# A sum of gates and mask for each head, made by a transfer and GpSimd instead of matmuls

## The chip, the cores and the metric

The kernel runs on 8 cores of one Trainium2 chip. Every core runs the same program on its own share of the tokens. The metric is the device time in microseconds (us) of the slowest core. Five engines work side by side in a core and meet by semaphores: TensorE (PE in the profile), VectorE (DVE), ScalarE (ACT), GpSimd (POOL) and SyncE (SP, which here only issues transfers). Sixteen DMA engines move data between the device memory and the on-chip memory (SBUF); matmuls write to the accumulator banks (PSUM, `ps`).

## The reference

One inference step of a layer with two kinds of attention heads, then an MLP. The prompt has 1024 tokens behind 16 learned meta tokens (1040 keys), and eight more single tokens decode against a paged cache. Of the 16 heads, 0 to 7 are stick-breaking, 8 to 15 are forgetting heads. For a forgetting head:

```
def forgetting_attn(q, k, v, cq, ck, qpos, kpos, kvalid):
    s = einsum('bqhd,bkhd->bhqk', q, k) / sqrt(HEAD_DIM)
    s = s + (cq - ck)                     # C = cumsum(log forget gate), one row per head
    mask = (kpos <= qpos) & kvalid
    p = softmax(where(mask, s, NEG))
    return einsum('bhqk,bkhd->bqhd', p, v)
```

The part of the sum that belongs to the query is constant along a row and drops out of the softmax. What is left is one number per head and key, the same for all queries, and the causal mask, one number per query and key, the same for all heads. Around it: RMS norms, one combined projection to queries, keys, values and gates, the output projection, and `x += relu(h @ w_up)^2 @ w_down`.

## The kernel before

Each core has 128 of the prompt's queries and one decoded token, and computes the keys and values of all 1040 prompt tokens itself, 256 value columns or two heads of keys at a time, in three passes of high and low parts (lines 1212 to 1214). Tokens are laid out in reverse, so that sums over later positions run along the free axis.

The order is written out by hand. `FILL`, `BEFORE_SCORES` and `BEFORE_VALUES` list the jobs that TensorE does while the other engines work on a head: projections of later keys (`K`), values (`V`), squares for the key norm (`N`), the decoded token's sums (`dec_...`) and the output projection (`O`). A job writes one of two PSUM banks in turn, and cannot start until the one two jobs earlier has been emptied, by ScalarE (`V`, `N` and some others) or by VectorE (`K`, `q`, `O`, `dec_...`).

For head n, `scores(n)` writes 128 queries x 1044 keys to three PSUM banks, 348 columns in each (four columns are padding). A forgetting head adds two matmuls per bank of queries by keys (line 1365) and a third, the gate matmul, whose weights pick the head's row out of `decay` (line 1370). `decay` holds the running sums of the gates in rows 0 to 7 and what their rounding lost in rows 32 to 39; ScalarE writes the first (line 741), VectorE the second (line 1024), at about 56 us. Then VectorE adds the mask and takes the row's maximum in one instruction (`largest`, line 1050) and negates it (line 1053), ScalarE takes the exponential with the row's sum (`weights_of`, line 651), VectorE divides (`normalise`, lines 1059 and 1061), and TensorE turns the weights block by block (`turn`, line 1389), which ScalarE and VectorE copy out (lines 660, 665, 1070). After each second head `values` multiplies by the values (line 1410) and ScalarE moves the result (line 670). `scores(n+1)` stand ahead of the last block of `turn(n)`, and `largest(n+1)` waits for both.

GpSimd writes out keys (`keys_out`, line 512) and values (`values_out`, lines 516 and 518) and gathers the pages of the cache (`gather`, line 502), in an order fixed by the head number. SyncE streams the weights in; from 287 us on it prefetches tiles of the MLP (line 485).

After head 15 come the rest of the output projection (line 1512) and the MLP: 32 pairs of an up tile (16 matmuls in the profile, line 1700) and a down tile (6 matmuls, line 1708).

## Time and profile before

| | before |
|---|---|
| runs | 439.2, 440.29, 472.08 us; median 440.29 us |
| profiled execution | 439.99 us |
| its span, slowest core (core 1) | 438.3 us |
| spans of the eight cores | 434.9 to 438.3 us |
| TensorE busy | 425.3 us (97%) |
| VectorE busy | 296.8 us (68%) |
| ScalarE busy | 219.6 us (50%) |
| GpSimd busy | 50.4 us (12%) |
| data moved by DMA | 73.21 MB, mean 167 GB/s |

The span runs from the first to the last instruction of a core; the profiled execution's own time is 1.7 us longer. Matmuls are pipelined, so the durations of neighbours overlap and a busy TensorE is not one at its peak. The granted clock is the mean share of 2.4 GHz that TensorE had. A row of the timeline begins with the start and the duration in us; in brackets behind it stands how long the engine had been idle and what ended that.

### The profile page before, as it was taken

To read this page: it belongs to the slowest core of one execution; us is meant where nothing else is said; L and a number is where in the kernel's file an instruction comes from. 1 tells how busy PE (TensorE), PEld (TensorE's weight loads), DVE (VectorE), ACT (ScalarE), POOL (GpSimd) and SP (SyncE) were. 2 spreads that over 40 slices of the span, in tenths; PEclk is the share of its full clock that TensorE was granted. 3 is DMA by queue.
4 is the path that set the end of the run, shared out by engine and by line. 5 is a ranking of instruction groups with operands and counts; after the bars stand their busy time and mean duration, and the time that the engine had idled before them with its cause. 6 is when DMAs were issued, how large, how long until landed. Compare 5 with 4: busy or idle time off the path is not lost. (4 is left out here: it accounts for less than half of the span.)

```text
span 438.3 us, 7934 instructions; the slowest of 8 cores (434.9 to 438.3 us)
## 1 busy us (share of the span) xinstructions
PE 425.3 (97%) x3206; PEld 387.7 (88%) x3206; DVE 296.8 (68%) x441; ACT 219.6 (50%) x393; POOL 50.4 (12%) x63
## 2 busy tenths in 40 slices
PE   7999999999999999999999999988999999999997
PEld 6997999999989998988889979977788999999995
DVE  3895477676487585676443477647638988888885
ACT  4866353363263455376254146154238666666660
POOL 1035100000210310011001612500000000000000
PEclk9999999999999999999999999998999999999999
DMA  7964382610523292016201923687894899999701
GB/s 188 315 232 144 100 201 91 194 48 1 133 98 109 87 258 90 1 40 205 95 3 67 204 69 106 179 237 225 254 341 141 267 316 329 326 342 329 265 0 50
DMA packets 21046, 73.21 MB, mean 167 GB/s; under 512 B 3165, under 2 KB 3169, under 8 KB 21010
## 3 DMA queue, kind: packets, MB, share of 16 engines
q1 hardware_dynamic: 16018, 55.71, 40.4%
q0 software_dynamic: 4992, 16.99, 14.2%
q8 instruction: 26, 0.43, 0.4%
q14 instruction: 10, 0.08, 0.1%
HBM read 63.60 MB, written 9.09 MB: 166 GB/s over the span
## 5 line engine op out<-in xcount | busy, mean ns | idle before, releaser
L1212 PE MATMUL ps<-sb_w_hi,sb_h_hi 128*128 128x256 f32 (+3 forms) x240 | 68.5, 285 | 0.0
L1213 PE MATMUL ps<-sb_w_lo,sb_h_hi 128*128 128x256 f32 (+3 forms) x240 | 67.3, 281 | 0.0
L1214 PE MATMUL ps<-sb_w_hi,sb_h_lo 128*128 128x256 f32 (+3 forms) x240 | 67.2, 280 | 0.0
L1700 PEld LDWEIGHTS ps<-sb_h,sb_late 128*128 128x128 f32 x512 | 61.6, 191 | 3.0 <-issue 0.9
L1700 PE MATMUL ps<-sb_h,sb_late 128*128 128x129 f32 x512 | 62.3, 274 | 0.8 <-ACT sb_h L1603 0.8
L1212 PE MATMUL ps<-sb_h_hi,sb_w_hi 128*128 128x348 f32 (+1 forms) x192 | 62.5, 325 | 0.0
L1213 PE MATMUL ps<-sb_h_lo,sb_w_hi 128*128 128x348 f32 (+1 forms) x192 | 61.9, 322 | 0.0
L1214 PE MATMUL ps<-sb_h_hi,sb_w_lo 128*128 128x348 f32 (+1 forms) x192 | 61.7, 322 | 0.0
L1212 PEld LDWEIGHTS ps<-sb_w_hi,sb_h_hi 128*128 128x128 f32 (+1 forms) x240 | 42.2, 176 | 2.8 <-ACT sb_norm L614 1.6
L1213 PEld LDWEIGHTS ps<-sb_w_lo,sb_h_hi 128*128 128x128 f32 (+1 forms) x240 | 42.3, 176 | 0.6
L1214 PEld LDWEIGHTS ps<-sb_w_hi,sb_h_lo 128*128 128x128 f32 (+1 forms) x240 | 42.2, 176 | 0.6
L1593 ACT ACTIVATE sb_d_hi<-sb_late 128x1024 fp32r<-128x1024 f32 x32 | 33.8, 1056 | 12.8 <-PE ps L1708 12.8
L1638 DVE TENSOR_TENSOR sb_d_lo<-sb_late,sb_d_hi 128x1024 fp32r<-128x1024 f32 x32 | 39.1, 1224 | 0.9
L1667 DVE SCALAR_TENSOR_TENSOR sb_new_sum<-sb_late,sb_u,sb_new_sum 128x1024 f32<-128x1024 f32 x31 | 39.6, 1279 | 0.0
L1212 PEld LDWEIGHTS ps<-sb_h_hi,sb_w_hi 128*128 128x128 f32 x192 | 36.1, 188 | 1.1 <-issue 1.0
L1214 PEld LDWEIGHTS ps<-sb_h_hi,sb_w_lo 128*128 128x128 f32 x192 | 36.2, 188 | 0.0
L1213 PEld LDWEIGHTS ps<-sb_h_lo,sb_w_hi 128*128 128x128 f32 x192 | 36.2, 188 | 0.0
L889 DVE TENSOR_TENSOR sb_k<-ps,sb_rstd 128x348 f32<-128x348 f32 (+1 forms) x24 | 12.3, 512 | 20.0 <-PE ps L1214 14.0
L1365 PE MATMUL ps<-sb_ks,sb_qs 128*128 128x348 f32 x96 | 24.5, 357 | 0.0
L1389 PE MATMUL ps<-sb_ident,sb_w 64*128 64x64 f32 (+1 forms) x144 | 21.7, 269 | 1.3 <-DVE sb_w L1061 1.3
L1708 PE MATMUL ps<-sb_d_hi,sb_u_hi 128*128 128x512 f32 x64 | 22.5, 433 | 0.0
L766 ACT ACTIVATE sb_w<-sb_w 128x1040 f32<-128x1040 f32 x8 | 8.6, 1072 | 26.0 <-DVE sb_w L1095 26.0
(271 smaller groups left out, 787.3 us busy)
## 6 DMA issues: line engine op xcount, KB each, us to landing
sb_late<-w_late SPq DMA_DIRECT2D x64, 512.0 KB, 6.8
sb_raw<-w_first SPq DMA_DIRECT2D x22, 512.0 KB, 6.7
k_out<-sb_k POOLq DMA_DIRECT2D x8, 520.5 KB, 6.2
v_out<-sb_v POOLq DMA_DIRECT2D x4, 1024.0 KB, 6.2
sb_raw<-w_late SPq DMA_DIRECT2D x8, 512.0 KB, 4.9
sb_raw<-x_all SPq DMA_DIRECT2D x4, 521.0 KB, 8.7
sb_v<-x_all SPq DMA_DIRECT2D x4, 521.0 KB, 13.6
sb_cache<-w_v SPq DMA_DIRECT2D x2, 528.0 KB, 9.5
```

The costliest lines, as they stand in the source:

```text
L766: act.activation(b["w"][:, 0:TP], b["w"][:, 0:TP], ACT.Exp).then_inc(s["p_done"], 1)
L889: dve.tensor_tensor(b["k"][:, t0:t1], bank[:, 0:t1 - t0], b["rstd"][:, t0:t1], ALU.mult).then_inc(done, 1)
L1212: pe.matmul(out, hi[0], hi[1], start=start, stop=False, skip_group_check=True)
L1213: pe.matmul(out, hi[0], lo[1], start=False, stop=False, skip_group_check=True)
L1214: return pe.matmul(out, lo[0], hi[1], start=False, stop=stop, skip_group_check=True)
L1365: pe.matmul(z, b["qs"][:, n % 2, part, :], b["ks"][:, n % 2, t0:t1], start=(part == 0), stop=False)
L1389: last = pe.transpose(ps[0:keys, TURN_BANKS[r % 2], j * P + q0:(j + 1) * P], w[q0:, blk * P:blk * P + keys], b["ident"][q0:, q0:])
L1593: act.activation(d_hi[:, j % RING, :], tile("down", j), ACT.Copy).then_inc(d_high, 1)
L1638: dve.tensor_tensor(d_lo[:, j % RING, :], tile("down", j), f(d_hi[:, j % RING, :]), ALU.subtract).then_inc(low, 1)
L1667: dve.scalar_tensor_tensor(new_sum[:, :], tile("down", j), new, new_sum[:, :], ALU.mult, ALU.add).then_inc(low, 1)
L1700: last = pe.matmul(up_bank(j), tile("up", j)[:, k * P:(k + 1) * P], h2[:, k, :], start=(k == 0), stop=(k == KT - 1))
L1708: last = pe.matmul(ps[:, DOWN_BANKS[i], :], uu[:, j % RING, :], ww[:, j % RING, part_of], start=(j == 0 and uu is u_hi and ww is d_hi), st ...
```

## The change

The gate matmuls are gone, and with them `sel` and the split into high and low rows. VectorE scans the gates' sums straight into rows 0 to 7 of `decay`. GpSimd writes these eight rows of 1040 numbers to a buffer in device memory, `decay_rows`. For each forgetting head, one row of it is then read back to all 128 partitions: for head 8 by GpSimd, for heads 9 to 15 by a transfer that ScalarE issues behind an exponential (`fetch_bias`). GpSimd adds the mask to it in place (`add_mask`), and `largest` reads this sum where it read the mask. The sum lies in `decay`; for heads 13 and 15 it lies in a part of the value buffer that is free by then. `largest` waits for the addition.

```
@@ heads_pool
+        def add_mask(n):
+            place = bias_place(b, n)
+            if n == LAST:
+                pool.wait_ge(s["pv"], LAST - 1)
+                pool.wait_ge(s["v_out"][0], 64)
+                pool.memset(place[:, TP:], NEG)
+            if n > NH // 2:
+                pool.wait_ge(s["bias_in"][n % 2], 16 * ((n - NH // 2 + 1) // 2))
+            else:
+                pool.wait_ge(s["first_bias"], 16)
+            pool.tensor_tensor(place[:, 0:TP], place[:, 0:TP], b["mask_fox"][:, 0:TP], ALU.add).then_inc(s["biased"], 1)
...
-        pool.memset(f(b["decay"][:, :]), 0.0).then_inc(s["decay_zero"], 1)
...
+        pool.wait_ge(s["decay_sum"], 1)
+        pool.dma_start(d["decay_rows"], b["decay"][0:H_FOX, 0:TP]).then_inc(s["rows_out"], 16)
         values_out(0)
         keys_out(0)
         for n in range(NH):
+            if n == 2:
+                pool.wait_ge(s["rows_out"], 16)
+                pool.dma_start(bias_place(b, NH // 2)[:, 0:TP], d["decay_rows"][0].partition_broadcast(P)).then_inc(s["first_bias"], 16)
+                add_mask(NH // 2)
+            elif n in (8, 9):
+                add_mask(n + 1)
...
             if n in (3, 7, 11):
                 values_out(n // 4 + 1)
+            if 10 <= n < LAST:
+                add_mask(n + 1)
+            if n in (12, 13):
+                add_mask(n + 2)
@@ heads_scalar
+        def fetch_bias(n):
+            if n == LAST:
+                act.wait_ge(s["pv"], LAST - 1)
+                act.wait_ge(s["v_out"][0], 64)
+            act.dma_start(bias_place(b, n)[:, 0:TP], d["decay_rows"][n - NH // 2].partition_broadcast(P)).then_inc(s["bias_in"][n % 2], 16)
...
-        act.activation(b["decay"][0:H_FOX, 0:TP], b["a"][0:H_FOX, 0:TP], ACT.Copy).then_inc(s["decay_hi"], 1)
...
                 weights_of(n)
+                fetch_bias(n + 1)
+                if n == LAST - 1:
+                    fetch_bias(n + 2)
...
         weights_of(13)
+        fetch_bias(15)
         own_keys_high(7, 0)
@@ heads_vector
-        lf, total = second(b)[0:H_FOX, :], b["a"][0:H_FOX, 0:T]
+        lf, total = second(b)[0:H_FOX, :], b["decay"][0:H_FOX, 0:T]
...
-        dve.tensor_tensor(b["decay"][32:32 + H_FOX, 0:TP], total[:, 0:TP], f(b["decay"][0:H_FOX, 0:TP]), ALU.subtract
-                          ).then_inc(s["decay_lo"], 1)
...
-            dve.tensor_tensor_reduce(thirds(b["w"]), ps[:, 0:3, 0:THIRD], thirds(b["mask_fox"]), 1.0, NEG, ALU.add, ALU.max,
+            dve.wait_ge(s["biased"], n - 7)
+            dve.tensor_tensor_reduce(thirds(b["w"]), ps[:, 0:3, 0:THIRD], thirds(bias_place(b, n)), 1.0, NEG, ALU.add, ALU.max,
@@ heads_tensor, scores
-                else:
-                    g = n - NH // 2
-                    last = pe.matmul(z, b["sel"][:, g:g + 1].broadcast_to([P, P]), b["decay"][:, t0:t1],
-                                     start=False, stop=True)
```

GpSimd, from the key output of head 11 to its last transfer, before (`cache_v` gathers fetch values of the last pages, `cache_k` keys):

```order
L512 DMA k_out<-sb_k 128x1041 [waits k_done]
L516 DMA v_out<-sb_v 128x8x256 [waits act_empty]
L518 DMA v_out<-sb_v 17x256
L502 DMA sb_cache<-cache_v,sb_rows 128x512 [waits dec_k] x4
L502 DMA sb_a<-cache_v,sb_rows 128x512 [waits dec_k] x2
L512 DMA k_out<-sb_k 128x1041 [waits k_done]
```

and the same stretch now (line 526 is `add_mask`, line 510 `gather`, line 533 `keys_out`):

```order
L533 DMA k_out<-sb_k 128x1041 [waits k_done]
L537 DMA v_out<-sb_v 128x8x256 [waits act_empty]
L539 DMA v_out<-sb_v 17x256
L526 TENSOR_TENSOR sb_decay<-sb_decay,sb_mask_fox 128x1040 [waits bias_in0]
L510 DMA sb_cache<-cache_v,sb_rows 128x512 [waits dec_k] x3
L521 MEMSET sb_v 128x4 [waits v_out0,pv]
L526 TENSOR_TENSOR sb_v<-sb_v,sb_mask_fox 128x1040 [waits bias_in1]
L526 TENSOR_TENSOR sb_decay<-sb_decay,sb_mask_fox 128x1040 [waits bias_in0]
L510 DMA sb_cache<-cache_v,sb_rows 128x512 [waits dec_k]
L510 DMA sb_a<-cache_v,sb_rows 128x512 [waits dec_k] x2
L533 DMA k_out<-sb_k 128x1041 [waits k_done]
L526 TENSOR_TENSOR sb_v<-sb_v,sb_mask_fox 128x1040 [waits bias_in1]
```

The addition for head 12 stands behind the value output and ahead of three gathers, those for heads 13 and 14 between gathers, and that for head 15 is last, behind the last key output. The one for head 11 stands ahead of the two gathers into `sb_a` in the part not shown.

TensorE, the scores of head 15, before:

```order
L1365 MATMUL ps<-sb_ks,sb_qs 128x348 [waits qs_lo,decay_lo,ks_lo,mx]
L1365 MATMUL ps<-sb_ks,sb_qs 128x348
L1370 MATMUL ps<-sb_decay,sb_sel 128x348
L1365 MATMUL ps<-sb_ks,sb_qs 128x348 x2
L1370 MATMUL ps<-sb_decay,sb_sel 128x348
L1365 MATMUL ps<-sb_ks,sb_qs 128x348 x2
L1370 MATMUL ps<-sb_decay,sb_sel 128x348
L1389 MATMUL ps<-sb_ident,sb_w 16x128 [waits turn_act]
```

and now:

```order
L1422 MATMUL ps<-sb_ident,sb_w 128x128 x3
L1401 MATMUL ps<-sb_ks,sb_qs 128x348 [waits qs_lo,ks_lo,mx]
L1401 MATMUL ps<-sb_ks,sb_qs 128x348 x5
L1422 MATMUL ps<-sb_ident,sb_w 16x128 [waits turn_act]
L1376 MATMUL ps<-sb_cache,sb_dec_t 32x512 [waits cache_in0,dec_e,dve_empty]
```

Nine matmuls became six, and nothing else moved on TensorE.

## Rows read from the trace of the kernel before

**Rows 1.** The page: busy time of each engine; TensorE's busy tenths in 40 slices.
```profile
PE 425.3 (97%) x3206; PEld 387.7 (88%) x3206; DVE 296.8 (68%) x441; ACT 219.6 (50%) x393; POOL 50.4 (12%) x63
...
PE   7999999999999999999999999988999999999997
```

**Rows 2.** The chain of waits, its last TensorE piece: start, duration, line, instructions.
```profile
429.64 4.11 PE ps L1708 x18
```

**Rows 3.** All gate matmuls (shortest/median/longest ns); then the timeline in head 12's scores.
```profile
L1370 PE MATMUL ps<-sb_decay,sb_sel x24: 316/322/326, 201.8 to 309.6; 128*128 128x348 f32 x24
...
272.24 0.32 PE L1370 MATMUL ps<-sb_decay,sb_sel 128*128 128x348 f32 x1
272.40 0.48 PE L1365 MATMUL ps<-sb_ks,sb_qs 128*128 128x348 f32 x2
```

**Rows 4.** Timeline of SP's issues: the first six tiles of the MLP.
```profile
287.00 3.44 SPq L485 DMA_DIRECT2D sb_late<-w_late  x6
```

**Rows 5.** Timeline in head 9: ScalarE empties a bank; TensorE's weight load behind it.
```profile
223.77 0.47 ACT L607 ACTIVATE sb_v<-ps,sb_rcol 128x256 f32<-128x256 f32 x1
...
224.29 0.30 PEld L1274 LDWEIGHTS ps<-sb_norm,sb_blockones 128*128 128x128 f32 x2 [0.53 <-ACT sb_v L607]
```

**Rows 6.** Timeline of GpSimd; then all its gathers of one kind (ns as above).
```profile
1.63 0.29 POOL L410 TENSOR_SCALAR_AFFINE_SELECT sb_ident<-sb_ident 128x128 f32<-128x128 f32 x1 [0.16 <-POOL sb_later L407]
...
25.18 0.98 POOL L525 MEMSET sb_decay<- 128x1044 f32 x1
...
273.69 1.89 POOL L502 DMA_INDIRECT sb_cache<-cache_v,sb_rows  x1 [0.27 <-issue]
...
L502 POOL DMA_INDIRECT sb_cache<-cache_v,sb_rows x12: 946/973/1885, 148.9 to 282.3; - x12
```

**Rows 7.** Issue to landing: x tiles (page); gathers of 243 to 249 us; last key output.
```profile
sb_v<-x_all SPq DMA_DIRECT2D x4, 521.0 KB, 13.6
...
DMA to landing us min/median/max: 5.5/5.9/6.4
...
DMA to landing us min/median/max: 8.7/8.7/8.7
```

**Rows 8.** Timeline: exponential of head 10, maximum of head 11.
```profile
243.29 1.17 ACT L651 ACTIVATE sb_w<-sb_w,sb_nmx 128x1040 f32<-128x1040 f32 x1
...
257.67 1.25 DVE L1050 CUSTOM_DVE_ANT_0 sb_w<-ps,sb_mask_fox 128x1044 f32<-128x1044 f32 x1
```

**Rows 9.** Timeline of VectorE around the maximum of head 12.
```profile
273.44 1.24 DVE L947 TENSOR_TENSOR sb_ks<-sb_k,sb_ks 64x1042 fp32r<-64x1042 f32 x1
274.71 1.25 DVE L1050 CUSTOM_DVE_ANT_0 sb_w<-ps,sb_mask_fox 128x1044 f32<-128x1044 f32 x1
...
279.35 0.52 DVE L889 TENSOR_TENSOR sb_k<-ps,sb_rstd 128x348 f32<-128x348 f32 x1 [3.20 <-PE ps L1214]
```

**Rows 10.** Timeline of heads 13 to 15: maxima, TensorE's waits, head 13's accumulator read.
```profile
292.79 1.25 DVE L1050 CUSTOM_DVE_ANT_0 sb_w<-ps,sb_mask_fox 128x1044 f32<-128x1044 f32 x1 [3.30 <-PE ps L1389]
295.39 0.19 ACT L651 ACTIVATION_READ_ACCUMULATOR sb_w<-sb_w,sb_nmx 128x1 f32 x1
296.94 1.73 PE L1389 MATMUL ps<-sb_ident,sb_w 64*128 64x64 f32 x8 [1.30 <-DVE sb_w L1061]
303.07 1.25 DVE L1050 CUSTOM_DVE_ANT_0 sb_w<-ps,sb_mask_fox 128x1044 f32<-128x1044 f32 x1
307.17 0.36 PE L1320 MATMUL ps<-sb_dec_mx,sb_ones 128*128 128x8 f32 x2 [0.84 <-DVE sb_dec_mx L1187]
310.19 1.25 DVE L1050 CUSTOM_DVE_ANT_0 sb_w<-ps,sb_mask_fox 128x1044 f32<-128x1044 f32 x1 [0.88 <-PE ps L1389]
```

**Rows 11.** Windows (busy of five engines, clock, DMA) of cores 1 and 0; core 0's maxima.
```profile
297.00:299.00 2.00, 2.00 (x11) 1.88 (x12) 1.72 (x4) 1.93 (x4) 0.01 (x1) 0.50 0.98 293
...
297.00:299.00 2.00, 2.00 (x17) 1.81 (x18) 1.79 (x5) 1.93 (x4) 0.05 (x1) 1.00 1.01 305
...
L1050 DVE CUSTOM_DVE_ANT_0 sb_w<-ps,sb_mask_fox x8: 1245/1245/1246, 203.8 to 308.8; 128x1044 f32<-128x1044 f32 x8
```

More of the change, by code:

```diff
@@ L256, in cache_slot, with f, bias_place @@
     return b["a"][:, (slot - CACHE) * (D // 2):(slot - CACHE + 1) * (D // 2)]
+def f(ap):
+    return ap.bitcast(F32)
+def bias_place(b, n):
+    if n in (LAST, LAST + 2):
+        return b["v"][:, 0, :, :].rearrange("p j n -> p (j n)")[:, 0:TZ]
+    return b["decay"][:, :]
 def page_logs(b):
     return b["o"][0:PAGES, :, :].rearrange("p k t -> p (k t)")[:, 0:PAGE * H_FOX]
-def f(ap):
-    return ap.bitcast(F32)
 def flat(ap):
@@ L316, in attention_phase @@
         mask_sb=m.buf("mask_sb", TZ, dtype=BF16), mask_fox=m.buf("mask_fox", TZ, dtype=BF16),
-        decay=m.buf("decay", TZ, dtype=F32R), sel=m.buf("sel", H_FOX, dtype=F32R),
+        decay=m.buf("decay", TZ),
         a=m.buf("a", TZ), w=m.buf("w", TZ), turned=m.buf("turned", 2, NBLK, P), q=m.buf("q", PAIRS, NQ),
@@ L340, in attention_phase @@
     s |= {n: m.sem(n) for n in names}
+    s["bias_in"] = m.sems("bias_in", 2)
     constants(nc, d, b, s)
@@ L344, in attention_phase @@
         heads_pool(block, d, b, s)
-        heads_scalar(block, b, s)
+        heads_scalar(block, d, b, s)
         heads_vector(block, b, s)
@@ L428, in _ @@
             dve.memset(b["blockones"][:, :], 0.0).then_inc(s["copied"], 1)
-            dve.memset(f(b["sel"][:, :]), 0.0).then_inc(s["copied"], 1)
+            dve.memset(b["decay"][:, TP:], NEG).then_inc(s["copied"], 1)
             dve.memset(b["own_head"][:, :], 0.0).then_inc(s["copied"], 1)
@@ L568, in front_values, with heads_scalar @@
     return ps[:, FRONT_BANKS[blk], 0:GATED]
-def heads_scalar(block, b, s):
+def heads_scalar(block, d, b, s):
     ps, psf = b["ps"], b["psf"]
@@ L754, in _ @@
                 if n == 0:
-                    act.wait_ge(s["decay_lo"], 1)
+                    act.wait_ge(s["gate"], 1)
                 act.activation(thirds(b["a"]), ps[:, 0:3, 0:THIRD], ACT.Exp).then_inc(s["e_done"], 1)
@@ L1364, in scores @@
                 for part in range(2):
-                    pe.matmul(z, b["qs"][:, n % 2, part, :], b["ks"][:, n % 2, t0:t1], start=(part == 0), stop=False)
+                    last = pe.matmul(z, b["qs"][:, n % 2, part, :], b["ks"][:, n % 2, t0:t1], start=(part == 0),
+                                     stop=(fox and part == 1))
                 if not fox:
                     last = pe.matmul(z, b["identb"][:, :], b["mask_sb"][:, t0:t1], start=False, stop=True)
-                else:
-                    g = n - NH // 2
-                    last = pe.matmul(z, b["sel"][:, g:g + 1].broadcast_to([P, P]), b["decay"][:, t0:t1],
-                                     start=False, stop=True)
             last.then_inc(s["z"], 1)
@@ L1755, in build @@
     d |= {n: nc.dram_tensor(n, shape, F32, kind="ExternalOutput").ap() for n, shape in outputs.items()}
+    d["decay_rows"] = nc.dram_tensor("decay_rows", [H_FOX, TP], F32, kind="Internal").ap()
     decoder(nc, d)
```

11 lines of the change are left out of this document (2 added, 9 removed).

## The prediction

> **What bounds the kernel now.** The page comes first: TensorE is busy for 97% of the span, GpSimd for 12%, and in 40 equal slices of 11 us TensorE's digit is 9 nearly everywhere up to 280 us [rows 1]. The chain of waits, read backwards, ends in TensorE's last down products and is almost all TensorE from 334 us on [rows 2]; there the MLP runs without a gap, and nothing of the change touches it. So the change is worth what it moves the start of that stretch. Between 200 and 323 us (heads 8 to 15) I went through the timeline of each engine for the places where TensorE waits or is waited for: the bank that ScalarE empties late in heads 9 and 11 [rows 5], and the tail of heads 13 to 15, where TensorE runs out of other work and follows the chain scores, maximum, exponential, division, transpose [rows 10]. Heads 0 to 7 have TensorE busy throughout (digit 9 in slices 6 to 18) [rows 1], so what VectorE and ScalarE save near 55 us (one copy and one difference of 8 rows) is worth nothing: it lies beside the projections of that place.
>
> **What is removed.** 24 gate matmuls leave TensorE. Their own duration is 322 ns, but they are pipelined: from the start of one to the start of the next matmul is 0.16 us (272.24 to 272.40) [rows 3]. Three per head are 3 x 0.16 = 0.48 us, eight heads 3.84 us.
> In heads 8 to 12 TensorE is busy nearly throughout, so each 0.48 us moves everything behind it. Heads 9 and 11 hold a wait for ScalarE, whose start hangs on the maximum and through it on the end of the scores, so they keep their 0.48 us. The maxima of heads 13 and 15 waited for TensorE (3.30 and 0.88 us idle) and come 0.48 us earlier [rows 10]. The maximum of head 14 started at 303.07 without idle time, behind VectorE's own work, and TensorE waits for VectorE shortly after it (0.84 us at 307.17): there the 0.48 us becomes a longer wait and I count nothing. Sum: 7 x 0.48 = 3.36 us.
>
> **What is added on ScalarE.** Seven transfers are issued there, each behind the exponential of a head. The trace has no issue on ScalarE. The nearest row is SP's: six in 3.44 us, 0.57 us each [rows 4]. It lies between nothing (the sequencer issues while the exponential, 1.17 us [rows 8], still runs) and 0.57 us. It matters in heads 9 and 11, where the very next instruction empties the bank that TensorE waits for (0.53 us idle for it) [rows 5]. I take 0.2 us each, 0.4 us together, nearer to hidden; the ends are 0 and 1.14 us. In the other heads ScalarE idles behind it. In head 13 the issue stands ahead of the copies of the last keys; the cover is the 3 us until the scores of head 14, which TensorE does not reach before its own queued work.
>
> **What is added on GpSimd.** One addition of 128x1040 per head, and two small transfers early on (the rows out and head 8's row in), near 55 to 80 us, where GpSimd then idles until 112 us. The trace has no two-operand operation on GpSimd. Below: a pure write of 128x1044 took 0.98 us. A selection, which reads and writes 128 columns, took 0.29 us, so 1040 columns would be 8.1 x 0.29 = 2.4 us; with the second operand read apart, at most double, 4.7 us [rows 6]. I take 2.4 us, since that row reads and writes as the addition does. The Trainium skill (GPSIMD Engine Reference, Engine selection) speaks against the placement: elementwise work on two inputs belongs on VectorE, GpSimd being about twice as slow. No run here shows that yet; by it the addition would be about 2 x 1.25 us, and the sum stays as it is.
> What this delays is read head by head, with the sum due when the maximum starts:
> - Head 11: transfer issued behind the exponential, 243.29 + 1.17 = 244.5; maximum at 257.67 [rows 8]. The gathers issued from 243 to 249 us landed within 6.4 us [rows 7]; 244.5 + 6.4 + 2.4 = 253.3. Hidden, 4 us to spare. Heads 9 and 10 have more. The gathers that queue behind the addition move from 247 to 254 us and are used at 280 us.
> - Head 12: the addition stands behind the value output, so it starts about 273.5, where the next gather started before (273.69) [rows 6], and ends about 275.9; the maximum wanted to start at 274.71. It is late by 1.2 us (3.5 us with the long addition). Behind it VectorE waited 3.20 us for TensorE before 279.35 [rows 9], so TensorE sees nothing.
> - Heads 13 and 14: issued about 277.6 behind the late maximum, landed by about 285, added by 290. Due at 292.79 and 303.07. Hidden. The last three gathers and the last key output queue behind these two additions, 6 us later than before, and are used about 310 us.
> - Head 15: issued about 295.6 (the exponential's accumulator was read at 295.39), due at 310.19 - 0.48 = 309.7 [rows 10]. The key output issued at 296.12 in this loaded stretch took 8.7 us to land [rows 7]; 295.6 + 8.7 + 2.4 = 306.7. Three us to spare: the thinnest cover of all.
> The eight transfers write 4.3 MB more. Their price as a broadcast of one row is not shown; between 5.5 us (the fastest gather of rows 7) and 13.6 us (the median of the slowest loads) [rows 7] I take the 8.7 us of the neighbour in the same stretch.
>
> **The sum.** Profiled execution: 439.99 - 3.36 + 0.4 = 437.0 us. The median of the runs is 440.29, 0.3 above it, so I forecast 437.3 us.
>
> **Rivals.**
> - **The sum of head 15 comes late** (the other side). If the broadcast takes 13.6 us and the addition 4.7, it is ready at 295.6 + 13.6 + 4.7 = 313.9, against 309.7: VectorE and everything behind its queue stand 4.2 us, and the exponential, division and transposes of the last head come after it with little left to cover them. 437.3 + 4.2 = 441.5 us. The point where it decides: above 11.7 us of landing at 2.4 us of addition the gain begins to go, above 14.7 us (a lateness of 3 us) the kernel is slower than before. For it: SP's prefetch of six tiles begins at 287.00 and fills the DMA engines [rows 4]. Against it: the 8.7 us. 17%.
> - **VectorE and GpSimd hold each other up.** A gather's issue took 1.89 us at 273.69, while VectorE worked through its low key parts and the maximum from 273.44 on, where the shortest took 0.95 us: GpSimd is slower beside some VectorE work [rows 6, 9]. If the reverse holds, an addition of 2.4 us that falls between 304 and 308 us meets small two-operand operations and the division of head 14, which TensorE waits for; one meeting costs up to 2.4 us: 439.7 us. The Trainium skill (SBUF — State Buffer, Who interferes with whom) would make this the rule, an exclusive lock in which the later comer stands for the whole instruction. The long gather issue agrees in kind; nothing yet shows VectorE standing. 20%.
> - **The clock.** On the profiled core TensorE was at a mean of 0.50 (1.2 GHz) in 297 to 299 us, after it had idled 1.30 us before 296.94, while core 0 stayed at 1.00 (2.4 GHz) there [rows 10, 11]. The last maximum was at 310.19 on this core and at 308.8 on core 0 [rows 10, 11]: 1.4 us. If all cores escape the drop, 435.9 us: 10%. A second drop in the thinner tail would give 438.7 us, 6%.
> - **It does nothing.** If each head's end hung on VectorE as head 14's does, nothing of the 3.36 us would be left: 440.3 us. Against it, the idle time that VectorE spends waiting for TensorE in heads 13 and 15. 3%.
>
> **How the numbers follow.** My forecast, 437.3 us, has 44%. Low end: all eight heads gain and the clock does not drop, 440.29 - 3.84 - 1.4 = 435.0 us. High end: the late head 15, 441.5 us. About 2% of the timing is what a measurement of this kernel can tell from no change; that is 8.8 us, and no case here is that large for a gain. Slower by that much needs a broadcast that takes over 25 us, in several heads: 4%. Faster by 2%: 1%. Within: 95%.
>
> **What would show it.** After the change: TensorE with 24 matmuls fewer and scores of six; the maximum of head 15 some 3 us earlier than 310.19; GpSimd's additions near 2.4 us each; VectorE's maximum waiting for GpSimd in head 12 only, about a microsecond, with TensorE busy there. Wrong, if VectorE waits for GpSimd ahead of the last maximum, if the issue on ScalarE stands visibly between exponential and bank in heads 9 and 11, or if VectorE's own operations are longer beside the additions.

## The result: 1.4% slower, and the profile after

The changed kernel took 447.67 us in the median of ten runs (444.79 to 485.19), the kernel before 441.06 us on the same chip. The ratio is 1.0143, with an interval of 1.0106 to 1.018. Forecast were 437.3 us and a range of 435.0 to 441.5 us, so the time lies outside the range, on the other side. (In some executions one half of the chip ran at a lower clock and took longer; all ratios and mean spans below leave these executions, or that half, out, and no ratio stands where too few were left.) Later, on another chip, the changed kernel came out at 1.0118 (1.0079 to 1.0157). The profiled execution took 446.49 us, its slowest core (core 7) 444.7 us.

The page of the changed kernel, busy times and TensorE's busy tenths in slices of 11 us, to be held against [rows 1]:

```profile
PE 423.4 (95%) x3182; PEld 384.7 (86%) x3182; DVE 301.1 (68%) x438; ACT 218.5 (49%) x392; POOL 67.2 (15%) x73
...
PE   8998899999999999999999979997998999999997
```

The 24 matmuls are gone (3206 to 3182), and GpSimd has 17 us more. TensorE has new holes in the slices from 256, 300 and 334 us. This is the slowest core, number 7: it was already 4 us behind the mean of the others at head 8's scores (205.4 us), before the first head that the change touches, and 6 us behind at head 11's. Five places tell the story. All are from core 1 unless another is named.

**Head 10: the key output.** VectorE empties the first bank of head 12's keys only when the last key output has landed, since it overwrites what is read. First two rows of before, then two rows of the changed kernel (timeline: start, duration, then in brackets the idle time and what ended it):

```profile
248.99 0.52 DVE L889 TENSOR_TENSOR sb_k<-ps,sb_rstd 128x348 f32<-128x348 f32 x1 [5.79 <-DMA k_out<-sb_k]
...
254.55 0.46 PE L1257 MATMUL ps<-sb_o_part,sb_ones 128*128 128x129 f32 x2 [0.54 <-DVE sb_o_part L1141]
```

```profile
249.59 0.52 DVE L929 TENSOR_TENSOR sb_k<-ps,sb_rstd 128x348 f32<-128x348 f32 x1 [7.31 <-DMA k_out<-sb_k]
...
250.17 0.43 PE L1250 MATMUL ps<-sb_h_hi,sb_w_hi 128*128 128x346 f32 x1 [1.34 <-DVE sb_k L929]
```

VectorE waited 5.79 us there before the change as well. TensorE had enough work to bridge the wait itself, but 5 us later it waited 0.54 us for VectorE, which was still behind (0.34 to 0.89 us on six of the eight cores). Now VectorE waits 7.31 us and TensorE 1.34 us with it: the bank is free later than before, though head 10 had begun 0.9 us earlier. The prediction did not look at this wait at all.

**Head 10: the addition for head 11.** On cores 4, 5 and 7 GpSimd's addition falls beside a product of VectorE that takes 0.69 us on the other cores. Core 7, GpSimd, VectorE and TensorE:

```profile
254.46 2.37 POOL L526 TENSOR_TENSOR sb_decay<-sb_decay,sb_mask_fox 128x1040 f32<-128x1040 f32 x1 [4.08 <-DMA sb_decay<-decay_rows]
...
254.70 2.67 DVE L1156 TENSOR_TENSOR sb_cache<-sb_cache,sb_q_spread 128x512 f32<-128x512 f32 x1
...
260.91 0.46 PE L1295 MATMUL ps<-sb_o_part,sb_ones 128*128 128x129 f32 x2 [2.86 <-DVE sb_o_part L1179]
```

TensorE then waits 1.84 to 2.86 us on these three cores where the others wait at most 0.90 us, and the longest wait is on the slowest core: it is the hole at 256 us. The prediction had head 11's sum as hidden, since it looked only at when the sum is due.

**Head 12: VectorE stands beside GpSimd's addition.** VectorE's timeline, with GpSimd's row between; compare [rows 9]:

```profile
273.76 2.79 DVE L984 TENSOR_TENSOR sb_qs<-sb_q,sb_qs 64x128 fp32r<-64x128 f32 x2
...
273.88 2.18 POOL L526 TENSOR_TENSOR sb_decay<-sb_decay,sb_mask_fox 128x1040 f32<-128x1040 f32 x1
...
277.74 1.25 DVE L1088 CUSTOM_DVE_ANT_0 sb_w<-ps,sb_decay 128x1044 f32<-128x1044 f32 x1
```

Two operations that take 0.61 us together elsewhere took 2.79 us; the second was over 0.5 us after the addition. The maximum came 3.0 us later than before (2.2 us from this, the rest from a later start), and was covered as forecast (head 13's maximum at 292.62, against 292.79).

**Head 15: the sum is late.** ScalarE's issue (ACTq is its sequencer), GpSimd's addition and VectorE's maximum; compare [rows 10]:

```profile
294.20 0.33 ACTq L691 DMA_DIRECT2D sb_v<-decay_rows  x1
...
308.49 2.17 POOL L526 TENSOR_TENSOR sb_v<-sb_v,sb_mask_fox 128x1040 f32<-128x1040 f32 x1 [11.65 <-DMA sb_v<-decay_rows]
...
310.83 1.25 DVE L1088 CUSTOM_DVE_ANT_0 sb_w<-ps,sb_v 128x1044 f32<-128x1044 f32 x1 [1.60 <-POOL sb_v L526]
```

The transfer took 14.2 us to land, against 7.7 to 8.7 us for the two of heads 13 and 14. On six of the eight cores VectorE waited for GpSimd there, 1.60 to 3.88 us.

**The clock.** Windows of core 5 (busy us of five engines, the granted clock third from the end):

```profile
316.00:318.00 2.00, 1.02 (x8) 0.97 (x8) 1.20 (x4) 1.06 (x2) 0.00 (x0) 1.00 1.00 311
318.00:320.00 2.00, 1.70 (x8) 1.63 (x8) 1.00 (x6) 0.00 (x0) 0.00 (x0) 0.63 1.02 389
320.00:322.00 2.00, 2.00 (x12) 1.65 (x11) 0.29 (x2) 0.38 (x1) 0.00 (x0) 0.52 1.02 418
```

TensorE had been busy for only 1.02 of 2 us while it waited for VectorE, which stood before the late maximum. Then it had half its clock (1.2 GHz) for 3.4 us. Between 200 and 430 us, the profiled execution before had two such drops on all cores together; the changed kernel had eleven. The price can be read from cores of one execution, by the time from head 13's scores to head 15's:

```
heads 13 and 14 together     no drop in them                   one drop in them
before                       16.2 (cores 0, 2, 3, 4, 6, 7)     17.6 (cores 1, 5)
changed                      15.7 (cores 3, 5, 7)              17.1 to 17.2 (cores 0, 1, 4)
```

A drop costs the core that has it 1.4 to 1.5 us. Nine more of them on eight cores are up to 1.7 us in the mean, out of 3.0 us by which the cores' mean span grew in these two executions (436.9 to 439.9 us). Four of them, on cores 3, 4, 5 and 7, lie behind the late maximum and so belong to head 15's sum.

What hangs on what is best seen from the eight cores' mean time between the starts of successive heads' scores, worked out from the timelines of all cores (the first kernels below are the experiments of the next section):

```
head:                      8     9    10    11    12    13    14   15 to end
before                  17.7  19.8  16.9  16.1  18.8   8.5   8.1  130.0
changed                 17.7  19.4  17.8  16.2  18.7   8.4   8.2  131.8
changed, again (i1)     17.7  19.4  18.9  16.3  18.7   8.0   8.3  132.0
e1 no gates             17.7  19.3  17.6  16.0  18.3   8.1   8.2  129.9
e3 no transfers         17.7  19.3  16.9  16.0  22.8   9.9   9.9  129.7
e4 early sum of 15      17.7  19.4  18.1  16.1  18.6   8.7   9.2  129.9
g1 VectorE adds         17.7  20.0  16.5  17.1  18.3   8.3  10.1  131.1
h1 keys first           17.7  19.4  15.9  16.5  18.7   8.2   8.5  131.8
h2 before, keys first   17.7  19.8  17.3  16.1  18.8   8.5   8.1  130.0
h3 combined             17.7  19.5  15.6  16.3  18.7   7.8   8.2  132.3
j1 combined, later      17.7  19.4  15.6  16.4  18.7   7.8   8.3  130.4
j2 hybrid, cores 0-3    17.7  19.3  15.6  16.0  18.3   8.2   8.0  130.0
```

From head 0's scores to head 8's nearly every core of every kernel takes 139.4 us (core 7 of the changed kernel 1.9 us more). Head 0's scores start between 60.8 and 62.4 us before and between 60.4 and 64.1 us now, as the first loads arrive. A row of the table is one execution, and head 10 differs between two of the same order of work: 16.9 us before and 17.5 us in i3, which is the same kernel up to there; 17.8 to 18.9 us in five executions of the changed order (changed, i1, e4, g2, g4).

### The profile page after: what moved, and what is told of

Its sections match the earlier page's. It is cut to its first block and busy times, and to the rows that moved or that the text cites. A ratio compares the mean times of both kernels' runs of the same rounds, so it can differ in the third digit from the quotient of the medians.

```text
span 444.7 us, 7892 instructions; the slowest of 8 cores (437.4 to 444.7 us)
## 1 busy us (share of the span) xinstructions
PE 423.4 (95%) x3182; PEld 384.7 (86%) x3182; DVE 301.1 (68%) x438; ACT 218.5 (49%) x392; POOL 67.2 (15%) x73
## 5 line engine op out<-in xcount | busy, mean ns | idle before, releaser
L929 DVE TENSOR_TENSOR sb_k<-ps,sb_rstd 128x348 f32<-128x348 f32 (+1 forms) x24 | 12.2, 510 | 20.3 <-PE ps L1252 19.6
L669 ACT ACTIVATE sb_ks<-sb_k 64x1042 fp32r<-64x1042 f32 x16 | 17.2, 1074 | 12.6 <-DVE sb_k L929 7.5
```

The source lines that it names most:

```text
L669: act.activation(b["ks"][at, h, 0:T], b["k"][at, :], ACT.Copy).then_inc(s["ks_hi"], 1)
L929: dve.tensor_tensor(b["k"][:, t0:t1], bank[:, 0:t1 - t0], b["rstd"][:, t0:t1], ALU.mult).then_inc(done, 1)
```

## The experiments

My theory after the result had four parts: the late sum of head 15, VectorE held up by the additions, the transfers' traffic, and a removal worth less than 3.36 us. The rival to each was that one of the others did it all. Where a ratio would be too coarse I give the mean span of the cores over all runs of a kernel; for the kernel before it is 437.7 to 438.6 us.

**e1: what the removal is worth.**

```
                 for part in range(2):
-                    pe.matmul(..., start=(part == 0), stop=False)
+                    pe.matmul(..., start=(part == 0), stop=(fox and part == 1))
-                else:                      # the gate matmul, with nothing in its place
-                    last = pe.matmul(z, b["sel"]..., b["decay"][:, t0:t1], start=False, stop=True)
```

> The kernel before without the 24 gate matmuls and with nothing in their place (the forget gates are left out of heads 8 to 15). If the removal is worth what I forecast, 3.4 us, the ratio is 0.992. Rival, lost cover: the gate matmuls also covered ScalarE's copy that the last block's transposes wait for, so TensorE waits about 0.3 to 0.5 us there in most heads, and the ratio is 0.996 to 0.999. Rival, clock: the thinner stretches of heads 13 to 15 bring further drops of the granted clock of 1.7 us each on most cores, ratio 1.000 or above.

Measured: 0.9952 (0.9902 to 1.0002), cores in the mean 1.9 us shorter (436.7 against 438.6). So the removal brings a little over half of what I counted, even with nothing in its place. The rows tell where it stays. On cores without a drop of the clock, heads 9, 12, 13 and 15 are 0.45 to 0.50 us shorter each (head 13 7.70 against 8.18 us, head 15 to the end 129.5 against 130.0 us), heads 8 and 11 0.05 and 0.13 us, head 14 not at all. Head 10 is 0.7 us longer in this execution. And TensorE, which now idles more, had six drops of the clock on five cores instead of two: that is what hides the gain of heads 13 to 15 in the table's means. Four heads at 0.48 us are 1.9 us.

**g3: the same 0.48 us added instead.**

```
+                    pe.matmul(z, b["sel"]..., b["decay"][:, t0:t1], start=False, stop=False)
                     last = pe.matmul(z, b["sel"]..., b["decay"][:, t0:t1], start=False, stop=True)
```

> The kernel before with each of the 24 gate matmuls issued twice (the gates of heads 8 to 15 count double). It asks what 0.48 us of TensorE per head is worth when it is added. If TensorE is the bound in all eight heads, 3.8 us more: ratio 1.009. If only heads 8 and 9 and 11 to 13 carry it, since head 10 hangs on the key output and heads 14 and 15 on VectorE, 2 to 2.5 us: 1.005. Taking them away gave 2.1 us (0.9952).

Measured: 1.0028 (0.995 to 1.0105); the cores' mean span is the sharper measure, 3.0 us longer. On cores without a drop of the clock heads 8, 9, 11, 12, 13 and 15 grow by 0.47 to 0.51 us each, head 10 by 0.1 us and head 14 not at all. The price is not the same in both directions: in heads 8 and 11 what is added pushes everything, and what is taken away uncovers the next wait. In head 8 that is a copy by ScalarE, which the last block of head 7's transposes waits for. After the change, the weight load of that block (core 1):

```profile
202.47 0.09 PEld L1422 LDWEIGHTS ps<-sb_ident,sb_w 128*16 128x16 f32 x1 [0.56 <-ACT sb_turned L699]
```

**e2: additions of one column.**

```
-            pool.tensor_tensor(place[:, 0:TP], place[:, 0:TP], b["mask_fox"][:, 0:TP], ALU.add)
+            pool.tensor_tensor(place[:, 0:1], place[:, 0:1], b["mask_fox"][:, 0:1], ALU.add)
```

> The changed kernel with all transfers and waits, but GpSimd's addition cut from 1040 columns to 1 for every head (the mask is left out of heads 8 to 15). If the additions hold VectorE up (lock), the long maximum work of head 12 goes from 2.8 us back to 0.6 us and the ratio falls from 1.014 to 1.006 or below. If the transfers are the cost (late landing of head 15's row, slower key output in head 10), GpSimd still gives head 15's sum late, 2.2 us earlier than in the changed kernel, and the ratio is 1.008 to 1.012.

Measured: 1.0048 (0.9998 to 1.0098); the stretch from head 15 to the end is still 131.4 us, and two cores still waited for GpSimd at the last maximum (1.82 and 1.96 us), because the row itself lands late. Two cores also waited for a weight tile of the output projection (2.94 and 1.81 us), which h3 will show again, and head 10 is as long as in the changed kernel (17.9 us) without any long operation of VectorE. The additions' length carries part of the loss, the transfers another.

**e3: additions without transfers.**

```
-            act.dma_start(bias_place(b, n)[:, 0:TP], d["decay_rows"][...].partition_broadcast(P))
...
-                pool.wait_ge(s["bias_in"][n % 2], ...)
+                pool.wait_ge(s["p_raw"], ...)      # the exponential of the head before
```

> The changed kernel without the seven transfers issued by ScalarE (the additions run on what is in the buffer, so the gates are wrong in heads 9 to 15); each addition waits for the exponential of the head before instead. If the transfers carry the loss (head 15's landing, head 10's key output), the ratio is 0.993 to 0.999. If the additions on GpSimd carry it, it stays at 1.008 or above. Nothing else differs from the changed kernel.

Measured: 1.0124 (1.0078 to 1.017), against what I expected of the transfers. The kernel was not the clean cut I meant it to be: without a landing to wait for, the additions of heads 13 and 14 start at 280.8 us, on top of VectorE's work, and head 12's stretch grows from 18.7 to 22.8 us. That makes it the clearest view of the lock. VectorE and GpSimd (core 1):

```profile
280.93 2.58 DVE L1099 TENSOR_SCALAR sb_w<-sb_w,sb_rden 128x1040 f32<-128x1040 f32 x1
283.44 2.66 DVE L1156 TENSOR_TENSOR sb_cache<-sb_cache,sb_q_spread 128x512 f32<-128x512 f32 x1
...
280.77 2.18 POOL L526 TENSOR_TENSOR sb_v<-sb_v,sb_mask_fox 128x1040 f32<-128x1040 f32 x1 [0.72 <-issue]
282.91 2.63 POOL L526 TENSOR_TENSOR sb_decay<-sb_decay,sb_mask_fox 128x1040 f32<-128x1040 f32 x1
```

The division normally takes 0.76 us and the product 0.68 us. Both last until the addition beside them is over, plus their own time; the second addition took 2.63 instead of 2.18 us, as the division ran first. The Trainium skill (SBUF — State Buffer, Who interferes with whom) states just this: whoever comes first holds the shared ports for the whole instruction. The trace agrees here. Where both start within 0.12 us of each other, as in head 12 above (273.76 and 273.88 us), VectorE stood although its row starts first: the rows are too coarse to tell who came first there.

**e4: head 15's sum earlier.** The last key factors (`rstd`) are not read after head 12's keys, so the sum of head 15 can lie there.

```
+    if n == LAST + 2:
+        return b["rstd"][:, :]
...                                      # in head 12, behind the squares of the last keys
+                    fetch_bias(15)
...
-        fetch_bias(15)                    # behind the exponential of head 13
```

> The changed kernel with a buffer of its own for head 15's sum (the root-mean-square factors of the keys, no longer read once the last keys are scaled), so that its transfer is issued about 288 us instead of 294 us. If head 15's late sum is the main loss, VectorE no longer waits for GpSimd ahead of the last maximum and the ratio falls from 1.014 to about 1.006. If the wait goes but the ratio stays at 1.012 or above, the loss lies in the clock drops or in contention. If the transfer is slowed wherever it stands, it lands after 302 us and part of the wait stays.

Measured: 1.0084 (1.0035 to 1.0132). The wait at the last maximum is gone on all eight cores and the last stretch is back at 129.9 us, but heads 13 and 14 together got 1.4 us longer: the addition now meets the low query parts of head 14, which wait for its end. Core 4:

```profile
296.25 2.41 DVE L991 TENSOR_TENSOR sb_qs<-sb_q,sb_qs 64x128 fp32r<-64x128 f32 x1
...
296.32 2.19 POOL L531 TENSOR_TENSOR sb_rstd<-sb_rstd,sb_mask_fox 128x1040 f32<-128x1040 f32 x1
```

**g1: VectorE adds itself** (on e4's kernel, the additions of heads 9 to 15 just before each maximum).

```
-                add_mask(n + 1)                               # GpSimd
+                dve.tensor_tensor(place[:, 0:TP], place[:, 0:TP], b["mask_fox"][:, 0:TP], ALU.add)
```

> The changed kernel with head 15's own buffer, and with the additions of heads 9 to 15 made by VectorE just before each maximum instead of by GpSimd (1.23 us each by the nearest row, the low key part). If the loss is that GpSimd's additions hold VectorE up and come late, VectorE's long quarter-microsecond operations (2.2 to 2.8 us beside an addition) are gone and the ratio is 0.998 to 1.003, in spite of 1.2 us more on VectorE in head 14. If the transfers themselves are the loss, it stays at 1.008 or above. If VectorE's own time in the tail decides, it costs 1.2 us in heads 14 and 15 each: 1.006 to 1.010.

The cores took 441.2 us in the mean, 3.5 us more than before. Of the three cases it is the last, in more heads than I had named: VectorE does the addition in 1.24 us, and most of these 1.2 us stand on the path in heads 9 (20.0 us), 11 (17.1), 14 (10.1) and 15 (131.1). The work is not hidden on either engine. (The Trainium skill, GPSIMD Engine Reference, Engine selection, has GpSimd about twice as slow for two inputs. The runs show 2.17 against 1.24 us, 1.75 times.)

**g2: no sum for head 15.**

```
-    if n in (LAST, LAST + 2):
+    if n == LAST:
...                                      # and no transfer and addition of head 15
+            dve.wait_ge(s["biased"], min(n, 14) - 7)
```

> The changed kernel without head 15's transfer and addition: its maximum reads head 14's sum (the gates of head 15 are wrong). It takes away both head 15's late sum and any collision in its place. If head 15's sum is the main loss, the last stretch (scores of head 15 to the end) falls from 131.8 to 130.0 us as before and the ratio from 1.014 to 1.004 or below; if the ratio stays at 1.010 or above, the loss lies in heads 10 to 14.

The cores took 439.0 us in the mean, 1.3 more than before on that chip. The last stretch is 130.2 us. So head 15's sum is worth some 1.6 us per core, the drops of the clock behind it included, and about 1 us stays, in head 10 (18.1 us; two cores had the addition beside VectorE's product there).

**g4: TensorE kept busy** by computing two output jobs twice.

```
-                for k in range(SB_PAIRS):
+                for k in [*range(SB_PAIRS)] * (2 if job[1] in (1, 5) else 1):
```

> The changed kernel with two jobs of the output projection (tiles 1 and 5, in heads 13 and 15) computed twice, so that TensorE has 1.2 us more of work just ahead of the places where it idles. If the drops of the granted clock (on all eight cores, 1.7 us each, four of them at 296 to 297 us and five at 305 to 321 us) come from that idling and are a cost of their own, some of them go and the ratio falls to 1.010 or below. If the clock is not at issue, the extra work costs nothing where TensorE waited or up to 1.2 us per job: 1.014 to 1.019.

Measured: 1.0076 (1.0001 to 1.0151). Drops of the clock between 290 and 330 us fell from ten to three over the eight cores, and the kernel was not slower for 1.2 us more of matmuls. That the added work is what avoided them is not shown: g2, with the same work as the changed kernel up to head 14, also escaped the drops at 296 us, and the ratio's interval overlaps that of the changed kernel. What a drop costs is shown by the cores of one execution, above.

**h1: the key output first.** The keys of pair 5 are ready at 229 us, but their output stands in GpSimd's queue behind three gathers that wait for TensorE, and is issued at 242 us.

```
+            if n == 9:
+                keys_out(5)
             for which, half, page in GATHERED_AT.get(n, ()):
                 gather(...)
-            if n % 2 == 1 and 7 <= n < 14:
+            if n in (7, 11, 13):
                 keys_out(n // 2 + 1)
```

> The changed kernel, with the key output of pair 5 issued by GpSimd ahead of head 9's three gathers instead of behind them (its keys are ready at 229 us, it is issued at 242 us today). If head 10's loss is that the emptying of the next keys' first bank waits for that output to land, the stretch from head 10's scores to head 11's falls from 17.8 to 15.7 us in the mean over the cores, the cores lie closer together, and the ratio falls from 1.014 to about 1.006. If contention by the transfers is what slows head 10, the stretch stays near 17.

Measured: 1.0037 (0.9989 to 1.0085). Head 10's stretch falls from 17.8 to 15.9 us, as expected; on none of the cores does the key output end VectorE's wait any more, and no addition meets VectorE's product. GpSimd and VectorE on core 5:

```profile
228.96 0.58 POOL L533 DMA_DIRECT2D k_out<-sb_k  x1 [1.40 <-DVE sb_k L1170]
237.44 1.04 POOL L510 DMA_INDIRECT sb_cache<-cache_k,sb_rows  x1 [7.91 <-PE ps L1367]
```

```profile
244.92 0.52 DVE L931 TENSOR_TENSOR sb_k<-ps,sb_rstd 128x348 f32<-128x348 f32 x1 [2.72 <-PE ps L1254]
```

One move of one transfer gives back about two thirds of the loss. The last stretch stays at 131.8 us: VectorE waited for head 15's sum on five cores (1.32 to 2.74 us), and TensorE for a weight tile of the output projection on four (0.22 to 2.41 us).

**h2: the same move in the kernel before** (the same diff).

> The kernel before with the same move of one key output and nothing else. The stretch of head 10 took 16.9 us in the mean, 16.1 on the core where the output landed first; so 0.8 us less and the ratio 0.998. If the wait was already fully covered there, 1.000.

Measured: 0.9982 (0.9936 to 1.0029), which does not rule out 1, the mean span 0.6 us shorter. On cores 4 to 7 head 10 took 16.1 us, on cores 0 to 3 17.9 to 20.1 us, longer than before. There TensorE stalled within a run of matmuls that wait for no semaphore (core 3):

```profile
248.86 0.32 PE L1214 MATMUL ps<-sb_h_hi,sb_w_hi 128*128 128x348 f32 x1
250.32 0.32 PE L1215 MATMUL ps<-sb_h_lo,sb_w_hi 128*128 128x348 f32 x1 [1.14 <-issue]
```

The stall belongs to the move. In all eight profiled executions with the key output moved, TensorE's signal for this bank came 1.2 to 4.5 us behind the modelled end of its last matmul, or a stall stands in the rows, on four cores of one half of the chip (on core 0 of h4 0.3 us), and on the other half nowhere. Of the twelve other executions only e1 shows the like, up to 1.06 us on three cores, and g1 0.41 us on one. What causes it no run shows.

**h4: no gates, key output first** (e1's and h1's diffs).

> The kernel before without the gate matmuls (gates left out of heads 8 to 15) and with the key output of pair 5 first: what the removal is worth once head 10 no longer hangs on that output. 0.9952 without the move, so 0.990 to 0.992 with it (head 10's stretch from 17.6 to 15.7 us). If the removal's gain is lost elsewhere (clock, last heads), 0.994 or above.

On cores 4 to 7 of the profiled execution head 10 took 15.6 us, and their spans were 432.5 to 434.9 us; the other four had stalls like h2's (up to 1.25 us). So the expectation is met on one half of the chip and open on the whole.

**h3: all three mended.** h1's diff, e4's buffer, and:

```
+            if n in (10, 11, 12):        # head 12's addition now ahead of values_out
+                add_mask(n + 1)
             if n in (3, 7, 11):
                 values_out(n // 4 + 1)
...
+                pool.wait_ge(s["ks_lo"], NH)   # head 15's addition: only beside VectorE's PSUM work
```

> The changed kernel with the key output of pair 5 first, head 12's addition ahead of the value output, and head 15's sum in a buffer of its own with its addition held until VectorE has made head 15's low keys (then VectorE has the maximum of head 14 before it, which reads PSUM). If the late sum, the lock and the key output are the whole loss, the maxima of heads 12 and 15 wait for no sum, VectorE's long quarter-microsecond operations are gone, and the ratio is 0.993 to 0.997, as without the gates. If the transfers or the thinner cover cost something of their own, 1.000 to 1.005.

Measured: 1.0027 (0.999 to 1.0064), the second case and not 0.995. No core waits for a sum at the last maximum, head 10 takes 15.6 us, heads 13 and 14 16.0 us. But the last stretch is the longest of all, 132.3 us. Core 6:

```profile
318.38 0.94 PE L1555 MATMUL ps<-sb_o,sb_raw 128*128 128x129 f32 x6
321.93 1.66 PE L1555 MATMUL ps<-sb_o,sb_raw 128*128 128x129 f32 x6 [2.61 <-DMA sb_raw<-w_late]
```

TensorE waits for a weight tile of the output projection, on five cores for up to 2.61 us, and the clock drops behind it on three. This tile took 11.1 us to land, against 3.2 to 6.0 us before on the four cores that recorded it. In the profiled execution before the change no core waited for it.

**i1: the changed kernel once more**, on the chip of the next three.

> The changed kernel itself once more, on the chip on which the three others run, as their anchor: ratio 1.014 as measured first (1.011 to 1.018). If the earlier runs on other chips mislead, it comes out at 1.006 or below.

Measured: 1.0118 (1.0079 to 1.0157): the chips may be compared. The cores took 441.4 us in the mean against 438.6 us, and eight in ten of them 436.9 to 445.5 us, against 435.9 to 440.9 us. The slowest of eight is what counts, so a wider scatter costs as well: 2.8 us are in the mean (3.4 us if only the executions behind the ratio are taken), the rest of the 5.2 us in the scatter.

**i4: no sums in heads 13 to 15** (on h3's kernel: their maxima read head 12's sum, and `fetch_bias` and `add_mask` stop at 12).

```
-            dve.wait_ge(s["biased"], n - 7)
+            dve.wait_ge(s["biased"], min(n, LAST - 1) - 7)
...
+                if n < LAST - 1:
+                    fetch_bias(n + 1)
```

> The combined kernel without the transfers and additions of heads 13, 14 and 15: their maxima read head 12's sum (the gates of heads 13 to 15 are wrong). 1.6 MB less is written between 279 and 300 us. If this traffic is what makes the output projection's weights late, no core waits for them and the ratio falls from 1.003 to 0.994 to 0.997. If the waits for weights stay, they come from TensorE being there earlier, not from the traffic.

Measured: 0.9918 (0.9882 to 0.9954). No core waits for weights, and the last stretch takes 129.6 us. The three transfers, with their additions, are worth 1.1% in this kernel.

**i2 and i3: two prefetched tiles moved**, in h3's kernel and in the kernel before.

```
-LATE_AT = {("W", RAW - 1): (0, 6), ("W", 5): (6, 10), ("W", 6): (10, 12), ("W", 7): (12, LATE)}
+LATE_AT = {("W", RAW - 1): (0, 6), ("W", 5): (6, 8), ("W", 6): (8, 12), ("W", 7): (12, LATE)}
```

> The combined kernel (ratio 1.0027), with only two instead of four down-projection tiles prefetched between the output projection's weight tiles 5 and 6, so that tile 6 is queued 1 MB earlier. In the combined kernel TensorE waited up to 2.6 us for such weights on five cores near 322 us, with a drop of the clock behind. If late weights are what holds it back, these waits go and the ratio falls to 0.996 to 0.999. If the transfers cost by something else, it stays at 1.002 or above.

> The kernel before with the same shift of two prefetched tiles and nothing else. It showed no wait for these weights, so 1.000 (0.998 to 1.002) is expected of every theory; a loss here would be later tiles of the MLP coming late.

Measured: 1.0035 (0.9989 to 1.0081) and 1.0076 (1.0038 to 1.0115). Neither is what I expected of late weights, and for one reason: the two tiles now stood between weight tiles 6 and 7 instead of ahead of 6, and TensorE waited on seven cores in each kernel, mostly at 325 to 329 us, some 4 us behind the place of h3. In the kernel before (core 5) and in the combined one (core 2):

```profile
328.26 3.16 PE L1512 MATMUL ps<-sb_o,sb_raw 128*128 128x129 f32 x13 [1.97 <-DMA sb_raw<-w_late]
```

```profile
326.90 2.49 PE L1555 MATMUL ps<-sb_o,sb_raw 128*128 128x129 f32 x13 [3.99 <-DMA sb_raw<-w_late]
```

i3 shows that the kernel before had these loads only just in time: a shift of 1 MB in one queue made it 0.8% slower.

**j1: prefetched tiles moved behind both weight tiles** (on h3's kernel; three of the six that stood between weight tiles 5 and 7, and not five as the expectation says).

```
+LATE_AT = {("W", RAW - 1): (0, 6), ("W", 5): (6, 8), ("W", 6): (8, 9), ("W", 7): (9, LATE)}
```

> The combined kernel with five of the down-projection tiles that were prefetched between the output projection's tiles 5, 6 and 7 moved behind tile 7, so that both tile 6 and tile 7 are queued earlier (the earlier shift helped tile 6 and made tile 7 late by up to 4 us). If the late weights are what the transfers cost in the combined kernel, no core waits for them and the ratio falls from 1.003 to 0.996 to 0.999. If the transfers then delay the down-projection tiles instead, the loss moves on behind 330 us and the ratio stays at 1.000 to 1.005.

Measured: 0.9984 (0.9952 to 1.0017). No core waits for the weights, the last stretch falls from 132.3 to 130.4 us, and the cores' mean span is 436.4 us, 2.0 below before, as without gates (1.9 below). So the places found are most of the loss. Not all of it: j1 has the moved key output, which e1 has not, and i4, without the last three sums, lies another 0.6 us lower (435.8 us).

**j2: a version meant to beat both.** Heads 13 to 15 keep their gate matmuls; the rows lie in the value weights' place, free by then.

```
-            if n in (10, 11, 12):
+            if n in (10, 11):                        # sums for heads 8 to 12 only
                 add_mask(n + 1)
+            if n == 11:
+                for i in range(2):                   # high and low rows, 33 KB each
+                    pool.dma_start(b["w_hi"][32 * i:32 * i + H_FOX, 0:TP], d["decay_hl"][i])
...
+                if n >= LAST:
+                    last = pe.matmul(z, b["sel"]..., b["w_hi"][:, t0:t1], start=False, stop=True)
```

> A version meant to beat both: heads 9 to 12 with the sums as in the combined kernel, heads 13 to 15 with gate matmuls as before (their rows, split in two parts at the start, come from memory into the value weights' free place by two transfers of 33 KB), key output of pair 5 first. It has 1.6 MB less traffic and no sums in the last three heads. By the runs: 0.9918 without gates in heads 13 to 15, and 3 x 0.48 us for their matmuls less what head 14 hides, 1.0 us, so 0.994. If it lies at 1.000 or above, the sums cost something in heads 9 to 12 too.

Measured: 0.9977 (0.9960 to 0.9995), 1 us faster than before, the only kernel here that computes every gate and lies below 1 with its whole interval. The moved key output alone gave 0.9982 in h2, on another chip, so how the gain divides between it and the gate matmuls of heads 8 to 12 is not shown; in the table heads 9 and 12 are 0.5 us shorter and head 10 1.3 us.

## Why the prediction was wrong, step by step

- **The removal (3.36 us)** was mis-sized: about 1.9 us (e1). I had asked in which heads TensorE is busy, and not what it would wait for 0.48 us earlier. In heads 8 and 11 that is ScalarE's copy, in head 10 the key output. Heads 9, 12, 13 and 15 gave what I counted, where the clock stayed up, and head 14, counted as nothing, gave nothing. The thinner tail also brought six drops of the clock instead of two.
- **The issues on ScalarE (0.4 us)** cost nothing. They run under the exponential (two in head 12; ACTq is the sequencer):

```profile
279.28 1.17 ACT L683 ACTIVATE sb_w<-sb_w,sb_nmx 128x1040 f32<-128x1040 f32 x1 [3.33 <-DVE sb_nmx L1091]
279.39 0.33 ACTq L691 DMA_DIRECT2D sb_v<-decay_rows  x1
279.74 0.45 ACTq L691 DMA_DIRECT2D sb_decay<-decay_rows  x1
```

- **The addition (2.4 us)** took 2.16 to 2.20 us alone. Its length was right, its effect on VectorE wrong.
- **Head 12** was late by 3.0 us and not 1.2, mostly since VectorE itself stood; the cover of 3.20 us held.
- **Head 11**, "hidden, 4 us to spare", was not: its sum was in time, but the addition held VectorE beside it, and TensorE waited 1.84 to 2.86 us on three cores.
- **The landing (8.7 us)** was right for heads 13 and 14 (7.7 to 8.7 us on core 1) and wrong for head 15 (12.2 to 15.0 us on the six cores that recorded it): the three us to spare were not there. I took the neighbour's value and gave the lateness 17%, although SP's prefetch stood in [rows 4]. It is the rival that came true, with its landing (13.6 us) and not its price: it had the long addition and 4.2 us; VectorE waited 1.60 to 3.88 us on six cores, and the last stretch grew by 1.8 us.
- **The lock** was a rival at 20%. It is real, but it cost time in head 10 and not between 304 and 308 us where I had looked for it. Its reach can be told from five kernels with additions. An operation of VectorE with two SBUF inputs, or the division, that begins beside an addition lasts until the addition ends and then takes its own time: the low query part 2.36 instead of 0.29 us, the key scaling 2.17 instead of 1.29, the division 2.56 instead of 0.76. One that reads PSUM does not notice (83 bank emptyings: 0.52 us in both cases), nor does a reduction of one SBUF input.
- **The clock** (6% for a second drop, at 1.4 us) was under-weighted: eleven drops instead of two on the eight cores. The price was right.
- **Not in the prediction at all**: the key output in head 10, the scatter of the cores, and the delay of what is queued at the end: 1.6 of the 4.3 MB more fall in a stretch where the DMA engines are full (share 0.98 to 1.02).
- **The likeliest case** was a sum of steps that each could only be late one by one. Three of the four places with thin cover gave way together, so the high end, taken from one of them alone, was too low.

What stays open: why the moved key output brings stalls of TensorE on one half of the chip, why the cores of the changed kernel start head 0 further apart, and how the 5.2 us divide exactly, since the parts overlap. Moving the key output gives back most of it (h1), but it takes away two things at once, the late bank and the addition beside VectorE's product in head 10, and only some 2 us of it are in the mean.

## What to carry to other kernels

Before counting a removed instruction, read what the next wait on its engine hangs on: a wait that another engine has already (5.8 us for a landing, of which TensorE saw 0.5 us) is the first to come up. When work moves to an engine that shares something with another, ask not only when its result is due but what the other engine does meanwhile. Traffic is work too: where the DMA engines are full, each transfer is paid by whatever stands behind it in the queues, even 30 us later. With eight cores and the slowest one counting, look at the scatter of the cores as well as at the mean.

## What the runs showed of the hardware

- An operation of VectorE with two SBUF inputs and an addition of GpSimd in SBUF exclude each other for a whole instruction, in both directions (0.69 us became 2.67 us, 2.18 us became 2.63 us); so does the division, with one SBUF tensor and a scalar for each row. Emptyings of PSUM banks are exempt (0.52 us beside an addition and without).
- One 128x1040 row broadcast from device memory took from 3.4 us (head 10's) to 16.2 us (head 15's, in i1) to land, by what else was queued.
- Half the clock lasted 3.4 us a time, in places several times that without a break (6.8 us behind h3's waits for weights); 3.4 us of it cost 1.4 to 1.5 us, and in the places read here TensorE had idled 1 to 3 us before.
- TensorE can stall for over a microsecond (1.14 us) within a run of matmuls that wait for nothing shown, on cores of one half of the chip at once. The DMA engines' mean share was 0.6 to 0.8 then, and the same on the half that did not stall.
